# Reordering the first loads, and the work that follows them, of a hybrid decoder layer

### Which function is being tuned?

```python
def rms_norm(x, g):
    xf = x.astype(jnp.float32)
    y = xf * lax.rsqrt(jnp.mean(xf * xf, axis=-1, keepdims=True) + EPS)
    return (y * g.astype(jnp.float32)).astype(x.dtype)
...
def hybrid_mixer(h, w_in, idx_k_g, idx_k_b, attn_norm_g, lower_bound, hgrn_norm_g, w_out):
    B, T, _ = h.shape
    proj = jnp.einsum('btd,de->bte', h, w_in)
    aq, ak, av, ag, iq, ik, iw, hq, hf, hi, hg = split_columns(proj)
    o_attn = sparse_attention(aq, ak, av, iq, ik, iw, idx_k_g, idx_k_b)
    o_attn = rms_norm(o_attn, attn_norm_g) * jax.nn.silu(ag)
    o_hgrn = rms_norm(hgrn2(hq, hf, hi, lower_bound), hgrn_norm_g).reshape(B, T, HGRN_WIDTH)
    o_hgrn = o_hgrn * jax.nn.silu(hg)
    mixed = jnp.concatenate([o_attn, o_hgrn], axis=-1)
    return jnp.einsum('bte,ed->btd', mixed, w_out)
...
        h = h + hybrid_mixer(rms_norm(h, mix_norm[l]), w_in[l], idx_k_norm_g[l], idx_k_norm_b[l],
                             attn_out_norm[l], lower_bounds[l], hgrn_out_norm[l], w_out[l])
    y = rms_norm(h, final_norm)
    return y[:, N_META:]
```

### Which lines change?

The four compute plans and the plan of loads are reordered over their first lines; everything behind keeps its order, and no work is added or dropped. Norm's weight (`gain`) goes from the fifth place of the load list to the first. Then follow tokens and weights of group hi by rising k, and the indexer's key and query weights come behind all of hi. ScalarE and VectorE split in that order. TensorE takes the products of hi by rising k over the four token tiles, up to k = 5. GpSimd splits `iq 3` behind the norms.

```diff
--- before.py
+++ after.py
@@ -99,9 +99,9 @@
 
 
 PE_PLAN = """
-hi 1 0, hi 3 0-1, hi 1 1, hi 0 0, hi 2 0, hi 0 1-3, hi 1 2, hi 2 1, hi 1 3-4, hi 3 2-3, hi 2 2, hi 0 4, hi 3 4
-hi 2 3-5, hi 1 5, hi 0 5, hi 4 0-1, hi 1 6-7, hi 3 5, hi 4 2, hi 0 6, hi 4 3, R 0, hi 4 4, hi 3 6-7, hi 0 7, hi 4 5
-hi 2 6, hi 4 6-7, ikw 0, hi 2 7, ikw 1-2, iq 0, R 1, iq 1-7, ikw 3-6, hf 0 1 0, ikw 7, hf 0 0 0, ikT, hf 0 0 1-2
+hi 0 0, hi 1 0, hi 2 0, hi 3 0, hi 0 1, hi 1 1, hi 2 1, hi 3 1, hi 0 2, hi 1 2, hi 2 2, hi 3 2, hi 0 3, hi 1 3, hi 2 3
+hi 3 3, hi 0 4, hi 1 4, hi 2 4, hi 3 4, hi 0 5, hi 1 5, hi 2 5, hi 3 5, hi 0 6, hi 1 6, hi 0 7, hi 1 7, hi 4 0-1, hi 2 6
+hi 3 6, hi 4 2-3, R 0, hi 4 4-5, hi 3 7, hi 4 6-7, ikw 0, hi 2 7, ikw 1-2, iq 0, R 1, iq 1-7, ikw 3-6, hf 0 1 0, ikw 7, hf 0 0 0, ikT, hf 0 0 1-2
 qT iq, hf 0 0 3, hf 0 1 1, hf 0 0 4, hf 1 0 0, hf 0 0 5-6, hf 0 1 2-5, hf 0 0 7, hf 1 0 1, hq 0, hf 0 1 6, kiT
 hf 0 1 7, hf 1 0 2, hq 1, hf 1 0 3, hf 1 1 0, hf 1 0 4, index 0, index 1, hf 1 0 5, hq 2, hf 1 0 6, hq 3, hf 1 0 7
 hq 4, hf 1 1 1-3, hf 2 0 0, hf 1 1 4-5, hf 2 0 1, hf 2 1 0, hf 1 1 6, index 2, hf 2 0 2, hf 1 1 7, index 3
@@ -121,8 +121,8 @@
 o1 4-7
 """
 ACT_PLAN = """
-hT 0, high hi 0, high hi 1, high hi 2, hT 1, hT 2, high ikw 0, hT 3, high iq 3, hT 4, high hi 3, norm 4, high hi 4
-hT 5, norm 3, hT 6, hT 7, norm 0, high iq 2, norm 1, high iq 1, high iq 0, R 0, out hi 1, norm 2, out hi 4
+hT 0, high hi 0, hT 1, high hi 1, hT 2, high hi 2, hT 3, hT 4, high hi 3, hT 5, norm 4, high hi 4
+hT 6, hT 7, norm 3, high ikw 0, norm 0, high iq 0, norm 1, high iq 1, high iq 2, high iq 3, R 0, out hi 1, norm 2, out hi 4
 high hf 2, high hf 0, out hi 0, out hi 3, R 1, high hf 1, out iq, high hf 3, high hq 3, high hq 2, out hi 2
 high hq 0, ikT, high hq 1, floor, qT iq, kiT, high ak 1, index 0, index 1, high ak 0, spread 0, index 2, index 3
 summed, spread 1, high aq 2, high ak 2, high aq 0, spread 2, spread 3, out hq, qT hq, logs, kdT 0, kdT 1, kdT 2
@@ -134,8 +134,8 @@
 probT 3, high o0 2, high o0 1, attn, out ag, high o1 2, qT ag, mix 0, high o1 3, low 0, low 1, final 0, final 1
 """
 DVE_PLAN = """
-lo hi 0, hT 0, hT 1, lo hi 1, lo hi 2, hT 2, hT 3, lo hi 3, hT 4, hT 5, lo hi 4, hT 6, hT 7, lo iq 2, lo ikw 0
-lo iq 1, own hi, lo iq 0, floor, lo hf 1, lo hf 2, lo hf 0, rope iq, lo hf 3, ikmul, lo hq 0, ikvar, qT iq, iktwo
+hT 0, lo hi 0, hT 1, lo hi 1, hT 2, lo hi 2, hT 3, hT 4, lo hi 3, hT 5, lo hi 4, hT 6, hT 7, lo ikw 0, lo iq 0
+lo iq 1, own hi, lo iq 2, floor, lo hf 1, lo hf 2, lo hf 0, rope iq, lo hf 3, ikmul, lo hq 0, ikvar, qT iq, iktwo
 lo hq 2, mulf 0 1, kiT, lo hq 1, floor2, index 0, mulf 0 0, lo hq 3, lo ak 0, mulf 1 0, gate 0, mulf 1 1, index 1
 index 2, index 3, summed, mulf 2 0, find 0, gate 1, take 0, mulf 2 1, find 1, take 1, find 2, mulf 3 0, take 2
 mulf 3 1, gate 2, gate 3, lo aq 0, qT hq, find 3, sums, take 3, decays, lo ak 3, find 4, take 4, find 5, take 5
@@ -148,12 +148,12 @@
 final 1
 """
 POOL_PLAN = """
-floor, lo iq 3, norm 4, ownT, norm 3, norm 0, norm 1, norm 2, ikrs, lo ak 1, lo ak 2, lo aq 1, lo av 1, kzero
+floor, norm 4, ownT, norm 3, norm 0, norm 1, norm 2, lo iq 3, ikrs, lo ak 1, lo ak 2, lo aq 1, lo av 1, kzero
 rotations, krope 0, lo av 2, krope 1, hnorm, lo av 3, krope 2, krope 3, lo ag 0, asum, final 0, final 1
 """
 SP_PLAN = """
-xT 0, w hi 1, w iq 3, w hi 0, gain, w hi 2, xT 1, xT 2, xT 3, w ikw 0, xT 4, w hi 3, x 4, w hi 4, xT 5, x 3, xT 6
-xT 7, ident, x 0, w iq 2, x 1, w iq 0, w iq 1, x 2, tables, w hf 2, w hf 0, w hf 1, w hq 3, w hf 3, w hq 2, w hq 0
+gain, xT 0, w hi 0, xT 1, w hi 1, xT 2, w hi 2, xT 3, xT 4, w hi 3, xT 5, x 4, w hi 4, xT 6, xT 7, ident, x 3, w ikw 0
+x 0, w iq 0, x 1, w iq 1, x 2, w iq 2, w iq 3, tables, w hf 2, w hf 0, w hf 1, w hq 3, w hf 3, w hq 2, w hq 0
 w hq 1, w ak 1, admit, pad, w ak 0, w aq 2, w aq 0, w ak 2, w aq 1, w ak 3, rotations, w av 1, w av 0, w aq 3
 w av 2, w hg 0, w hg 1, w hg 2, w ag 1, w av 3, w hg 3, w ag 2, w o0 3, w ag 0, w o1 0, w o1 1, w ag 3, w o0 0
 w o0 2, w o0 1, w o1 3, w o1 2, residual
```

### Where does the old version spend its time?

One profiled execution on the slowest core, in us unless ns is written; L12 is line 12 of the kernel. 1 busy time (PEld: TensorE's weight loads), 2 busy tenths in 40 slices (PEclk: granted clock), 3 DMA queues, 4 the chain that ended last, 5 costly groups with the idle time before them and its releaser, 6 DMA issues.

```text
span 196.8 us, 2887 instructions; the slowest of 8 cores (194.1 to 196.8 us)
## 1 busy us (share of the span) xinstructions
PE 172.0 (87%) x1032; PEld 145.3 (74%) x1032; DVE 137.8 (70%) x238; ACT 105.9 (54%) x164; POOL 44.5 (23%) x46
## 2 busy tenths in 40 slices
PE   0079998999699999995999999999999999998940
PEld 0047776777499889984999898798887887797730
DVE  0064363252989999989999959998559769278861
ACT  2087485839852535485792413079414966784351
POOL 4004108000020500040050293912370004001020
PEclk9999999999999999997599999999999999999996
DMA  6799999597960420559130322234500755576002
GB/s 158 241 297 245 231 364 309 171 320 273 257 210 2 129 84 3 201 170 342 39 107 0 110 108 47 87 104 139 202 14 3 245 182 213 169 189 180 0 0 53
DMA packets 10877, 30.50 MB, mean 155 GB/s; under 512 B 2208, under 2 KB 2784, under 8 KB 10864
## 3 DMA queue, kind: packets, MB, share of 16 engines
q1 hardware_dynamic: 10736, 30.06, 49.6%
q10 hardware_dynamic: 128, 0.27, 0.8%
HBM read 29.79 MB, written 0.26 MB: 153 GB/s over the span
## 4 chain that ended last, share of the span: by engine, by line
PE 60%; DMA 14%; DVE 9%; issue 5%; SPq 5%; ACT 3%; POOL 1%; POOLq 0%; DVEq 0%; ACTq 0%
PE psum L1164 12%; PE psum L1167 11%; PE psum L1170 11%; DMA x_t<-tokens 8%; DMA w_raw<-w_chunks 6%; PE psum L1212 6%; PE psum L1214 6%; SPq L528 5%; PE psum L1160 4%; DVE w_lo L513 3%; PE psum L1304 2%; PE psum L1290 2%; PE psum L1341 2%; PE psum L1259 2%; DVE small L920 1%
## 5 line engine op out<-in xcount | busy, mean ns | idle before, releaser
L513 DVE TENSOR_TENSOR w_lo<-w_raw,w_hi 128x1024 fp32r<-128x1024 f32 (+2 forms) x38 | 46.0, 1229 | 26.6 <-ACT w_hi L683 26.6
L683 ACT ACTIVATE w_hi<-w_raw 128x1024 fp32r<-128x1024 f32 (+2 forms) x46 | 46.1, 1026 | 17.3 <-DMA w_raw<-w_chunks 8.3
L1164 PE MATMUL psum<-hT_hi,w_hi 128*128 128x264 f32 (+1 forms) x136 | 41.0, 301 | 0.5 <-DVE f L901 0.5
L1170 PE MATMUL psum<-hT_hi,w_lo 128*128 128x264 f32 (+1 forms) x136 | 39.9, 293 | 0.6 <-DVE w_lo L513 0.6
L1167 PE MATMUL psum<-hT_lo,w_hi 128*128 128x264 f32 (+1 forms) x136 | 39.9, 293 | 0.0
L513 POOL TENSOR_TENSOR w_lo<-w_raw,w_hi 128x1024 fp32r<-128x1024 f32 x8 | 21.1, 2639 | 82.3 <-ACT w_hi L683 82.3
L1164 PE MATMUL psum<-w_hi,hT_hi 128*128 128x512 f32 (+1 forms) x64 | 26.6, 416 | 10.9 <-ACT w_hi L683 10.9
L1164 PEld LDWEIGHTS psum<-hT_hi,w_hi 128*128 128x128 f32 (+1 forms) x136 | 25.7, 189 | 2.8 <-DVE f L901 0.7
L1167 PEld LDWEIGHTS psum<-hT_lo,w_hi 128*128 128x128 f32 (+1 forms) x136 | 25.6, 189 | 1.6
L1170 PEld LDWEIGHTS psum<-hT_hi,w_lo 128*128 128x128 f32 (+1 forms) x136 | 25.5, 188 | 1.5 <-DVE w_lo L513 0.8
L1167 PE MATMUL psum<-w_lo,hT_hi 128*128 128x512 f32 (+1 forms) x64 | 26.3, 410 | 0.0
(11 more groups left out here) (187 smaller groups left out, 264.4 us busy)
## 6 DMA issues: line engine op xcount, KB each, us to landing
w_raw<-w_chunks SPq DMA_DIRECT2D x43, 512.0 KB, 5.5
xT<-tokens_t SPq DMA_DIRECT2D x8, 264.0 KB, 9.1
x_t<-tokens SPq DMA_DIRECT2D x3, 512.0 KB, 15.5
w_raw<-w_first SPq DMA_DIRECT2D x2, 256.0 KB, 5.1
x_t<-tokens SPq DMA_DIRECT2D x2, 256.0 KB, 11.7
x_t<-tokens SPq DMA_DIRECT2D x1, 320.0 KB, 15.2
w_raw<-w_ik SPq DMA_DIRECT2D x1, 288.0 KB, 8.6
kcos<-t_kcos SPq DMA_DIRECT2D x1, 264.0 KB, 6.4
```

Of the source, the lines that this page charges most:

```text
L513: return eng.tensor_tensor(low_part(c), raw(c), high_part(c).bitcast(F32), ALU.subtract)
L683: act.activation(high_part(c), raw(c), ACT.Copy).then_inc(whi.sem, 1)
L1164: pe.matmul(dst, a_hi, m_hi, start=first, stop=False)
L1170: return pe.matmul(dst, a_lo, m_hi, start=False, stop=last)
```

### What were the times without the change?

| what | value |
|---|---|
| time, median of 3 | 201.08 us (200.67 to 202.04) |
| the profiled execution, span of the slowest core | 196.8 us (cores 194.1 to 196.8) |
| TensorE matmul busy | 172.0 us (87%) |
| VectorE busy | 137.8 us (70%) |
| ScalarE busy | 105.9 us (54%) |
| GpSimd busy | 44.5 us (23%) |
| moved by DMA | 30.50 MB, mean 155 GB/s |
| chain of waits, by engine | PE 60%, DMA 14%, DVE 9%, issue 5%, SPq 5%, ACT 3% |

### What did the forecast say?

It took the kernel to be bound early by a late start, not TensorE's rate: 201.1 us less 4.2 for the earlier first matmul plus 0.7 for gaps gives 197.6 us, range 195.4 to 201.0.

### Faster or slower?

Slower: a run takes 3.3% more time than it did.

The changed kernel takes 207.4 us (median), the kernel before 201.56 us in the runs beside it; the ratio is 1.0326, 95% interval 1.0265 to 1.0387, so by the ratio about 6.6 us more. The profiled execution has spans of 200.7 to 206.1 us by core where the kernel before had 194.1 to 196.8.

What follows compares the result with a forecast made beforehand.

Steps and rivals of the forecast that it cites:

- the head start: First matmul about 4.2 us earlier at TensorE's start, expected to be kept to the end if the data keep up.
- 0.7 us of gaps: Taken off for a late indexer's query, a possible wait of R 0 for norm 1, and the hf weights' stretch.
- the matmul count: TensorE's number of matmuls, said to stay the same under the change.
- the late start: Kernel's beginning: norm's weight issued only at 2.60 us, ScalarE waiting 4.45 us for it, TensorE starting at 10.93 us.
- the alternating loads: Group hi: one k's loads take 1.7 to 1.9 us, its 12 matmuls 5.4 or 2.4 us, so loads keep ahead.
- a way in which the time would end slower: TensorE waits for R 0 and the query, hf splits no earlier: 5.6 us gaps, 202.5 us; over 1% slower 0.07.
- the DMA share of 0.64: DMA only 0.64 busy from 35 to 40 us, cited in weighing the gaps around the hf weights.
- the 12.53 us transfer: In the hf weights' stretch of the chain, issued when a hi 4 product freed its buffer, now about 3 us earlier.

### Why was the prediction wrong?

**The main cause, which it did not see: a PSUM bank changed hands.** The step that failed is the one that carries the head start through group hi to the end less 0.7 us of gaps: it treated the order of the products inside hi as free. The reordering of TensorE's first products (tile 0 before tile 1) also renumbers the PSUM banks, since these go round in the order of first products. The next group, ikw (the indexer's keys), thereby waits for the copy-out (ScalarE's copy of a finished sum out of its bank) of hi's token tile 0 and no longer for that of tile 1. ScalarE's list, which the change left as it was at this point, does tile 1 early and tile 0 only behind the splits of two weight chunks of the group after that, hf, whose loads landed at 45.5 and 46.7 us. TensorE, which had arrived at 36.1 us, stood still until 48.5 us: 12.4 us on the profiled core, 6.5 to 12.4 over the cores. By the medians of the cores, TensorE reached ikw 3.0 us earlier than before (37.1 us instead of 40.2), waited 8.3 us, and lost 2.1 us more by the clock (below), so it came to hf 7.0 us later; 6.6 us of this are left at the transposes of ikw and in the time. This is shown from both sides. With just the two copy-outs exchanged, the changed kernel fell from 207.4 us (ratio 1.0326) to 200.19 us (ratio 1.002). With just TensorE's first two steps exchanged, the kernel before rose to 205.65 us (ratio 1.0256, 1.0159 to 1.0353), with all loads in their old order.

**It could have been read in the code before the run.** The prediction compared when data arrive and how fast TensorE uses them, and said that the matmul count stays. It treated the order of products inside one group as free. The line that builds the bank turns from the list of first products, and the unchanged `out hi 1` ahead of `high hf 2, high hf 0, out hi 0`, show the mismatch.

**A second cost rides on the stall: the clock.** While TensorE idled, the granted clock of the profiled core fell to 0.50 to 0.54 (1.2 of 2.4 GHz), and the first dozen matmuls behind the gap started 0.43 us apart and not 0.23: 12 times 0.2 is 2.4 us. From the first ikw product to the first hf product, the same work, it took 12.2 us against 10.1 before (medians of the cores). The Trainium skill, TensorE: Matmul & The Clock Gate, in "What's actually happening", says that an idle TensorE is run at 1.2 GHz and a busy one at 2.4; the trace agrees: 1.00 up to the gap and in its first stretch, to 40 us, then 0.54 and 0.50, and 1.00 again from 55 to 60 us, behind matmuls at the lower clock.

**Right in part: the late start and its cause.** The forecast said that the wait for norm's weight (4.45 us) would go and that the first matmul would come at 6.5 to 7 us, 4.2 us earlier. The wait went. The first matmul came at 7.4 us on the profiled core and 8.2 us in the median, 2.5 us earlier. The term was too large because the forecast let ScalarE go on at about 5 us, when the weight is there, with its table load of 1.28 us already done. With norm's weight ahead of them the first tokens, which release that table load, landed at 4.5 to 5.9 us and not at 3.4 to 4.3, so the table load, the token split (0.73 us) and the weight split (0.61 us) all came behind them. Norm's weight alone at the front of the list gave 0.3 us, since the first hi weights then ended the wait; only with the alternating order do the 2.5 us come.

**Right: the alternating loads keep TensorE fed in group hi.** In the changed kernel it is busy for 5.00 us of every 5 from 10 to 35 us on the profiled core. On three other cores it waited 0.5 to 1.3 us for an inverse norm ahead of `R 0`, a wait that the forecast had named.

**Wrong: that the head start is kept to the end, less 0.7 us.** Even with the bank repaired it is nearly all gone. With the bank matched by TensorE's first two steps, the first matmul came 2.7 us earlier than in the kernel before, the first hf product 1.9 us, the transposes of ikw 0.3 us; with the copy-outs exchanged, which mends the same thing, the time was that of before (1.002, 0.9974 to 1.0066). With the first two steps exchanged, TensorE then waited on the profiled core 2.0 us for a copy-out that had stood behind late splits of iq, and 3.5 us for the low part of hf weights (each f32 operand is split into a high part, by ScalarE, and a low part, which needs the high one). The second wait also lowered the clock, to 0.50 from 55 to 60 us. The waits differ between cores, and the time is that of the slowest: in this kernel the core that waited 3.5 us for the low part ended last, with a span of 200.2 us, and the four that waited at most 0.3 us for it and at most 2.1 us for the copy-out had 192.9 to 195.3. The forecast did name a way in which the time would end slower (later loads, waits for `R 0` and the query's weights, hf splits that end no earlier), with gaps of 5.6 us and 202.5 us. Of it the hf splits came true, and they were worth the head start and not more; no wait for the query's weights shows.

**Where the head start goes.** The hf chunks stand in the one queue of loads behind the small tables (324 KB in seven transfers, six of them with rows of 512 bytes or less). In the changed kernel with TensorE's first two steps exchanged, the DMA engines of the profiled core were 7 to 21% busy from 36 to 40 us, at 17 to 64 GB/s, and the first hf split started at 44.2 us. With the tables behind two hf chunks (and the bank matched by the exchanged copy-outs) the DMA share was 0.93 and more, that split started at 41.9 us, TensorE's wait for the low part vanished on the profiled core, and the transposes of ikw came 1.2 us earlier than before the change. So the forecast misread a sign: it took the DMA share of 0.64 from 35 to 40 us in the kernel before as room for the hf loads, while they were already queued behind the tables (with only the tables moved the share there was 0.85), and it set the 12.53 us transfer in the stretch from 50 to 55 us, while it ran from 31.9 to 44.4. The Trainium skill, DMA: Bandwidth & Descriptors, says in "Queues, rings and completion order" that each DMA engine takes a ring's descriptors in order; the trace agrees as far as it shows it, in the 15.12 us that an hf chunk took from issue to landing in the changed kernel. Why the tables move so slowly is not shown. The time of the kernel with the tables later, 0.9944 of the kernel before with an interval from 0.9885 to 1.0004, does not establish a gain, so this is shown for the stages and stays open for the total. Its trace, from another chip, also had a granted clock of 0.81 to 0.88 from 20 to 35 us with TensorE busy, where the traces of the kernel before and of the changed one have 1.00. The tables' place alone, without the early start, gained nothing (1.0022, 0.9978 to 1.0066).

### What carries over to other kernels?

Where buffers or banks are handed out in the order of a list, a reordering of that list also decides who waits for whose release: after each change of an order, write down for every reused bank its old and new predecessor and where the release stands on the engine that gives it. An in-order engine makes a release as late as the latest load ahead of it, so cheap releases belong ahead of steps that wait for far-off data. And an early start is worth only what the next data-bound stage lets through: look for the first later step that waits for a load whose landing does not move. DMA engines that stand idle in a profile are not free capacity as long as a queue of small transfers is ahead of the load that matters.

### What did the runs show of the hardware?

A cast on VectorE and a subtraction on GpSimd slowed each other down. The changed plan moves one GpSimd split behind the norms, so that it meets VectorE's cast of a 64x448 table. GpSimd's and VectorE's rows of the changed kernel:

```profile
40.99 3.94 POOL L513 TENSOR_TENSOR w_lo<-w_raw,w_hi 128x1024 fp32r<-128x1024 f32 x1
...
42.66 2.52 DVE L912 CAST kept<-work 64x448 uint8<-64x448 f32 x1
```

In the kernel before, the cast took 0.38 us and the same split 2.41 us, apart from each other. In the new place the cast took 2.5 to 2.6 us and the split 3.9 to 4.0 us on every core of every kernel but one. That one core, in the run with the tables moved, tells most: there GpSimd's split began 0.4 us ahead of VectorE's step before its own split, not 0.1 us behind it, and GpSimd's split kept its time, VectorE's split beside it took twice its usual 1.21 us, and the cast, now behind GpSimd's split, took 0.38 us.

```profile
38.81 2.41 POOL L513 TENSOR_TENSOR w_lo<-w_raw,w_hi 128x1024 fp32r<-128x1024 f32 x1
...
39.88 2.43 DVE L513 TENSOR_TENSOR w_lo<-w_raw,w_hi 128x1024 fp32r<-128x1024 f32 x1
42.23 0.38 DVE L912 CAST kept<-work 64x448 uint8<-64x448 f32 x1
```

The ends say the same: the cast ended some 0.25 us behind GpSimd's split wherever the two met (45.18 and 44.93 us in the rows above). So in these rows one engine's instruction waits for the end of the other's. The Trainium skill, GPSIMD Engine Reference, "Specifications", says that GpSimd shares its SBUF interfaces with VectorE and that they contend when VectorE is in a two-port mode or reads two SBUF inputs; the trace agrees for VectorE's split, which reads two, and the cast contends as well. What it costs in total was not tried. In the changed kernel VectorE idles 10.9 us behind it, but in the run with the tables moved the hf splits on VectorE follow it at once, from 46.81 us, and it stands in the chain of waits there.

The other surprise was the crawl of the queue under the small tables: some 0.32 MB of them (112, 64, 64, 32, 32, 16 and 4 KB) held the hf chunks back while the DMA engines stood at 7 to 21% in the kernel with the bank matched by TensorE's first two steps.
